# Three blocks in one kernel: where compression and the two attentions of the first block get their inputs

### What does this kernel compute?

```python
# compression: 63 overlapping windows of 32 tokens, an MLP over each, for keys and for values
blocks = (kv[:, blk] + pe).reshape(B, nc, CMP_LEN * 64)
kc = silu(blocks_k @ w_ck1) @ w_ck2          # w_ck1: 2048 x 256
vc = silu(blocks_v @ w_cv1) @ w_cv2
# sparse attention: 4 heads, 3 branches: all keys, a window of 512 keys, the 63 compressed keys
o = g0 * attend(q, kc, vc) + g1 * attend(q, k_slc, v_slc) + g2 * attend(q, k_win, v_win)
# differential attention: 4 heads, two softmaxes over half heads of 32
a = softmax(q1 @ k1.T) - lam * softmax(q2 @ k2.T);  o = a @ v
# before them: h = rms_norm(x) @ w_in; after them: mixers (retention, SSM, gating), then x = mix @ w_out
```

### What was edited?

- `WindowTiles` takes compression's windows and the first of its two first-layer weights into the room of `x`; SP issues their loads at the end of `rows1p`'s loads, and VectorE adds the position terms there. The second weight is loaded in `compress`.
- `SparseTiles` holds the sparse attention's tiles; they are zeroed and loaded in `compress`'s block, which copies its two results straight into them. The store to scratch and the load back are gone.
- `DiffTiles` lies in the room of `x`; GpSimd zeroes and loads it for heads 0 and 1 at the start of the sparse attention's block. The mixers' constants are loaded by GpSimd in the differential attention's block.
- The block `fetch` is gone. The heads of both attentions are unrolled in place of the hardware loop.
- `x` is loaded again from `xT` in `mixers`, two chunks of 512 KB at each of the steps 3 to 6.

```diff
-def attention(core, name, iters, steps, loads, ahead=1):
+def attention(core, name, iters, steps, loads, begun, ahead=1, following=None, constants=None):
...
-        def rounds(eng, body):
-            with eng.Fori(0, iters // 2) as j:
-                for p in range(2):
-                    body(j * 2 + p, j, p)
+        def rounds(body, done=0):
+            for it in range(done, iters):
+                body(it, it // 2, it % 2)
...
+            begun.wait(pe)
+            rounds(body)
...
+            if following:
+                following.load(pool)
+            if constants:
+                constants.load(pool)
+            rounds(load, 2)
...
-def fetch(core, pairs, padded=(), ahead=None):
...
+class WindowTiles:
+    def __init__(self, core, ctx, x):
+        chunks = x[:, 0:4, :].rearrange("p k t -> p (k t)")
+        self.w1 = chunks.rearrange("p (l f) -> p l f", l=HALF_BLK)
+        self.kv = [x[:, 4 + i, :] for i in range(2)]
+        self.blk = [x[:, 6 + i, 0:HALF_BLK * NCMP].rearrange("p (l n) -> p l n", l=HALF_BLK) for i in range(2)]
...
+class SparseTiles:
...
+    def clear(self, v):
+        for tile in self.padded:
+            self.core.nc.vector.memset(tile[:, :], 0.0).then_inc(self.core.sem("cmp_cleared"), 1)
+    def load(self, sp):
+        sp.wait_ge(self.core.sem("cmp_cleared"), len(self.padded))
+        for to, of in self.pairs():
+            sp.dma_start(to, of).then_inc(self.core.sem("fetched"), 16)
...
+def compress(core, windows, nsa):
...
+                sp.dma_start(w1[1][half, :, :], d["nsa_w1"][1][:, ls, :]).then_inc(weighed[1], 16)
+            for i in range(2):
+                sp.dma_start(w2[i][:, :, :], d["nsa_w2"][i]).then_inc(weighed[1], 16)
+            nsa.load(sp)
...
-            for i in range(2):
-                sp.wait_ge(done, i + 1)
-                sp.dma_start(d["cmp_kT"][:, :] if i == 0 else d["cmp_v"][:, :], out[i][:, :]).then_inc(stored, 16)
-            sp.wait_ge(stored, 32)
...
+                to = nsa.kT["cmp"] if i == 0 else nsa.val["cmp"]
+                nc.vector.tensor_copy(to[0:m, 0:n], core.acc[4 + i][0:m, 0:n]).then_inc(done, 1)
...
+class DiffTiles:
+    def __init__(self, core, ctx, x):
+        self.q = [[x[:, 2 * p + i, :] for i in range(2)] for p in range(2)]
+        self.k = [[x[:, 4 + 2 * p + i, :] for i in range(2)] for p in range(2)]
...
+    def load(self, pool):
+        for tile in tiles:
+            self.core.nc.gpsimd.memset(tile, 0.0).then_inc(cleared, 1)
+        pool.wait_ge(cleared, len(tiles))
+        for to, of in [(self.late[:, :], self.core.d["mask_late"][:, :]), *self.head(0, 0), *self.head(1, 1)]:
+            pool.dma_start(to, of).then_inc(self.core.sem("diff_loaded"), 16)
...
 class ShortConvolution:   # runs beside rows1p
+        self.late.wait(sp, "scaled", KC)
+        self.windows.load(sp)
         sp.wait_ge(stored, 16 * self.CHUNKS)
...
+        self.windows.add(v)
...
 def mixers(core, c, high, low, x):
+                    for k in (2 * t - 6, 2 * t - 5) if 3 <= t < 7 else ():
+                        sp.dma_start(x[:, k, :], d["xT"][:, k, :]).then_inc(core.sem(f"x_in_{k}"), 16)
+                for k in range(KC):
+                    sp.wait_ge(core.sem(f"x_in_{k}"), 32)
```

More of the change, by code:

```diff
@@ L921, in body @@
                         sp.dma_start(part, result[k % 2][i * size:(i + 1) * size, :]).then_inc(sem[f"result_stored_{k % 2}"], 16)
-            rounds(sp, body)
+            rounds(body)
             for b in range(2):
@@ L930, in body @@
                 nl = len(loads(0, p))
-                pe.wait_ge(sem[f"att_loaded_{p}"], j * (16 * nl) + (at[f"att_loaded_{p}"] + 16 * nl))
+                if j:
+                    pe.wait_ge(sem[f"att_loaded_{p}"], at[f"att_loaded_{p}"] + 16 * nl * j)
                 def scores(k):
@@ L973, in body @@
                 mix(n - 1)
-            rounds(pe, body)
+            begun.wait(pe)
+            rounds(body)
         def take(eng, st, it, k, g):
@@ L1016, in body @@
                         take(nc.scalar, st, it, k, 1)
-            rounds(a, body)
+            rounds(body)
         @block.vector
@@ L1094, in body @@
                 results(n - 1)
-            rounds(v, body)
+            begun.wait(v)
+            rounds(body)
         @block.gpsimd
@@ L1103, in load @@
                     pool.dma_start(to, of).then_inc(sem[f"att_loaded_{p}"], 16)
-            rounds(pool, load)
+            if following:
[3 more added lines that the diff above has]
+            rounds(load, 2)
     nl = len(loads(0, 0))
-    total_by = {"att_loaded_0": 8 * nl * iters, "att_loaded_1": 8 * nl * iters, "scores": n * iters,
+    total_by = {"att_loaded_0": 8 * nl * (iters - 2), "att_loaded_1": 8 * nl * (iters - 2), "scores": n * iters,
                 "row_max": n * iters, "probs": n * iters, "mixed": n * iters, "result": n * iters,
@@ L1151, in compress, with add @@
-def compress(core):
+HALF_BLK = 16
+class WindowTiles:
+    def __init__(self, core, ctx, x):
+        self.core = core
+        chunks = x[:, 0:4, :].rearrange("p k t -> p (k t)")
+        self.w1 = chunks.rearrange("p (l f) -> p l f", l=HALF_BLK)
+        self.kv = [x[:, 4 + i, :] for i in range(2)]
+        self.blk = [x[:, 6 + i, 0:HALF_BLK * NCMP].rearrange("p (l n) -> p l n", l=HALF_BLK) for i in range(2)]
+        self.pe = [ctx.enter_context(core.nc.sbuf_tensor(f"cmp_pe{i}", [P, HALF_BLK], F32)) for i in range(2)]
+    def load(self, sp):
+        d, loaded, weighed = self.core.d, self.core.sem("cmp_loaded"), self.core.sem("cmp_weighed_0")
+        for i in range(2):
+            for h in range(2):
+                half, ls = slice(HD * h, HD * (h + 1)), slice(HALF_BLK * h, HALF_BLK * (h + 1))
+                sp.dma_start(self.kv[i][half, 0:NCMP * HALF_BLK], d["cols1"][KCMP + HD * i:KCMP + HD * (i + 1),
+                                                                            HALF_BLK * h:HALF_BLK * (h + NCMP)]).then_inc(loaded, 16)
+                sp.dma_start(self.pe[i][half, :], d["nsa_pe"][i][:, ls]).then_inc(loaded, 16)
+        for h in range(2):
+            sp.dma_start(self.w1[HD * h:HD * (h + 1), :, :], d["nsa_w1"][0][:, HALF_BLK * h:HALF_BLK * (h + 1), :]).then_inc(weighed, 16)
+    def add(self, v):
+        v.wait_ge(self.core.sem("cmp_loaded"), 16 * 8)
+        for i in range(2):
+            view = self.kv[i][:, 0:NCMP * HALF_BLK].rearrange("d (n l) -> d l n", l=HALF_BLK)
+            of = self.pe[i][:, :].unsqueeze(2).to_broadcast([P, HALF_BLK, NCMP])
+            self.core.nc.vector.tensor_tensor(self.blk[i], view, of, ALU.add).then_inc(self.core.sem("cmp_windows"), 1)
@@ new lines, with __init__, head, pairs @@
+class SparseTiles:
+    def __init__(self, core, ctx):
+        self.core = core
+        sb = lambda n, s: ctx.enter_context(core.nc.sbuf_tensor(n, s, F32))
+        self.kT = {b: sb(f"nsa_k_{b}", [P, SEQ]) for b in ("slc", "win")}
+        self.kT["cmp"] = sb("nsa_k_cmp", [P, P])
+        self.val = {b: sb(f"nsa_v_{b}", [P, NT, HD]) for b in ("slc", "win")}
+        self.val["cmp"] = sb("nsa_v_cmp", [P, HD])
+        self.late, self.early = sb("nsa_late", [P, P]), sb("nsa_early", [P, P])
+        self.unseen = sb("nsa_unseen", [P, NT, P])
+        self.valid = sb("nsa_valid", [P, 1])
+        self.q = [sb(f"nsa_q{p}", [P, SEQ]) for p in range(2)]
+        self.padded = [self.kT["slc"], self.q[0], self.kT["win"], self.kT["cmp"], self.val["cmp"], self.q[1]]
+    def head(self, it, p):
+        d = self.core.d
+        return [(self.q[p][0:HD, :], d["cols1"][ds(it * HD + NQ, HD), :]), (self.q[p][HD:HD + 1, :], d["nsa_slope"][ds(it, 1), :])]
+    def pairs(self):
+        d, kT, val = self.core.d, self.kT, self.val
+        cols, rows = d["cols1"], d["rows1"]
+        return [*self.head(0, 0),
+                (kT["slc"][0:HD, :], cols[KSLC:KSLC + HD, :]), (kT["slc"][HD:HD + 1, :], d["position"][:, :]),
+                (self.late[:, :], d["mask_late"][:, :]),
+                (val["slc"][:, :, :], rows[:, VSLC:VSLC + HD].rearrange("(t p) e -> p t e", p=P)),
+                (kT["win"][0:HD, :], cols[KWIN:KWIN + HD, :]), (kT["win"][HD:HD + 1, :], d["position"][:, :]),
+                (val["win"][:, :, :], rows[:, VWIN:VWIN + HD].rearrange("(t p) e -> p t e", p=P)),
+                (self.early[:, :], d["mask_early"][:, :]), (kT["cmp"][HD:HD + 1, :], d["centre"][:, :]),
+                (self.unseen[:, :, :], d["mask_unseen"][:, :, :]), (self.valid[:, :], d["has_compressed"][:, :]),
+                *self.head(1, 1)]
+    def clear(self, v):
+        for tile in self.padded:
+            self.core.nc.vector.memset(tile[:, :], 0.0).then_inc(self.core.sem("cmp_cleared"), 1)
+    def load(self, sp):
+        sp.wait_ge(self.core.sem("cmp_cleared"), len(self.padded))
+        for to, of in self.pairs():
+            sp.dma_start(to, of).then_inc(self.core.sem("fetched"), 16)
+    def wait(self, eng):
+        eng.wait_ge(self.core.sem("fetched"), 16 * len(self.pairs()))
@@ L1153, in compress @@
```

(116 more changed lines are left out.)

### What did one profiled run look like?

The page is one execution under the profiler, slowest core; times in us unless marked ns, Lnnn a source line. Parts: engine busy times, 40 slices in busy tenths (PEclk is TensorE's granted clock), DMA queues, the critical chain, the costliest instruction groups (busy, mean ns, idle before and its releaser), DMA issues. The chain is left out here.

```text
span 4714.5 us, 55607 instructions
## 1 busy us (share of the span) xinstructions
PE 4271.3 (91%) x21558; PEld 3505.4 (74%) x21558; DVE 1893.1 (40%) x3298; ACT 1342.0 (28%) x2358; POOL 1140.6 (24%) x555
## 2 busy tenths in 40 slices
PE   8998797877996888689999999999999999977897
PEld 6887675766674888567888886888788888856676
DVE  3021565671487665255235334000033333346433
ACT  3120232341322444322000103112243444443112
POOL 2220001052152666222222221221111111122323
PEclk9998898978997999899999999999999999978899
DMA  3233101041442110121111112332333334266422
GB/s 123 101 143 91 33 17 43 22 139 45 156 148 97 39 41 19 51 100 45 45 54 45 49 41 78 121 135 86 104 94 92 93 109 109 61 208 191 163 78 92
DMA packets 279789, 413.05 MB, mean 88 GB/s; under 512 B 53109, under 2 KB 188150, under 8 KB 273658
## 3 DMA queue, kind: packets, MB, share of 16 engines
q1 hardware_dynamic: 224250, 310.02, 21.4%
q10 hardware_dynamic: 53104, 94.92, 5.4%
q0 software_dynamic: 2192, 4.80, 0.4%
HBM read 286.18 MB, written 123.47 MB: 87 GB/s over the span
## 5 line engine op out<-in xcount | busy, mean ns | idle before, releaser
L163 POOL TENSOR_TENSOR weights_wlow<-weights_raw,weights_whigh 128x1024 fp32r<-128x1024 f32 (+1 forms) x236 | 695.9, 2970 | 2444.5 <-ACT weights_whigh L154 2444.5
L154 ACT ACTIVATE weights_whigh<-weights_raw 128x1024 fp32r<-128x1024 f32 (+1 forms) x236 | 266.2, 1162 | 1176.5 <-PE acc L313 791.0
L313 PE MATMUL acc<-h_high_half,weights_whigh 128*128 128x512 f32 x1408 | 553.7, 393 | 25.0 <-POOL weights_wlow L163 21.2
L313 PE MATMUL acc<-h_high_half,weights_wlow 128*128 128x512 f32 x1408 | 550.4, 391 | 0.0
L313 PE MATMUL acc<-h_low_half,weights_whigh 128*128 128x512 f32 x1408 | 550.4, 391 | 0.0
L313 PEld LDWEIGHTS acc<-h_high_half,weights_whigh 128*128 128x128 f32 x1408 | 265.9, 189 | 89.8 <-POOL weights_wlow L163 22.5
L3524 PE MATMUL acc<-h_high_half,weights_whigh 128*128 128x512 f32 x768 | 331.3, 431 | 0.0
L313 PEld LDWEIGHTS acc<-h_low_half,weights_whigh 128*128 128x128 f32 x1408 | 265.9, 189 | 55.8
L313 PEld LDWEIGHTS acc<-h_high_half,weights_wlow 128*128 128x128 f32 x1408 | 265.9, 189 | 55.7 <-issue 1.0
L3524 PE MATMUL acc<-h_low_half,weights_whigh 128*128 128x512 f32 x768 | 302.2, 393 | 0.0
L3524 PE MATMUL acc<-h_high_half,weights_wlow 128*128 128x512 f32 x768 | 300.8, 392 | 0.0
(11 more groups left out here) (536 smaller groups left out, 8174.2 us busy)
## 6 DMA issues: line engine op xcount, KB each, us to landing
weights_raw<-w_cols SPq DMA_DIRECT2D x94, 512.0 KB, 5.0
weights_raw<-w_ff SPq DMA_DIRECT2D x64, 512.0 KB, 3.8
weights_raw<-w_rows SPq DMA_DIRECT2D x30, 1024.0 KB, 7.1
att<-gated_result_sb SPq DMA_DIRECT2D x96, 130.0 KB, 2.2
merge_o_sb<-att SPq DMA_DIRECT2D x24, 520.0 KB, 6.7
rows<-norm_square ACTq DMA_DIRECT2D x48, 256.0 KB, 2.1
weights_raw<-w_out SPq DMA_DIRECT2D x24, 512.0 KB, 3.8
cols<-first_out ACTq DMA_DIRECT2D x40, 256.0 KB, 2.0
```

Of the source, the lines that this page charges most:

```text
L154: self.core.nc.scalar.activation(high[p][:, half * (KC // 2):(half + 1) * (KC // 2), :], raw[half], ACT.Copy).then_inc(self.core.sem("roun ...
L163: self.core.nc.gpsimd.tensor_tensor(low[p][:, hs, :], raw[half], high[p][:, hs, :].bitcast(F32), ALU.subtract).then_inc(self.core.sem("wei ...
L313: mm = nc.tensor.matmul(core.acc[b][:, :], wt[p][:, k, c * P:(c + 1) * P], h[:, k, half * HALF:(half + 1) * HALF], start=first, stop=final)
```

### How fast was the old version?

| | us |
|---|---|
| median of 3 runs (lowest, highest) | 4715.8 (4712.6, 4719.3) |
| the profiled execution, its own time | 4716.2 |
| span of its trace | 4714.5 |
| TensorE matmul busy (PE) | 4271.3 (91%) |
| TensorE weight load busy (PEld) | 3505.4 (74%) |
| VectorE (DVE) | 1893.1 (40%) |
| ScalarE (ACT) | 1342.0 (28%) |
| GpSimd (POOL) | 1140.6 (24%) |
| granted TensorE clock, mean share of full speed | 0.95 |

### Did it help?

The kernel now needs 1.4% less time.

| | before | after |
|---|---|---|
| median of 4 runs (lowest, highest), us | 4715.2 (4712.6, 4719.3) | 4651.9 (4647.4, 4655.0) |
| span of the profiled execution, us | 4714.5 | 4648.0 |
| TensorE matmul busy, us | 4271.3 | 4284.1 |
| granted TensorE clock, mean | 0.950 | 0.957 |

The changed kernel takes 0.9864 of the time (95% interval 0.9847 to 0.9881), 63.2 us less. TensorE is busy 12.8 us longer than before on the same 21558 matmuls, although less of its time is spent at the low clock. That is the first sign that something beside the waits changed.

What follows compares the result with a forecast made beforehand. The prediction took TensorE to set the pace through the first block. Handovers 58 us plus loop turns 7 us minus added work 2 us gave 63 us less, so 4653 us, with a range of 4635 to 4672.

Steps and rivals of the forecast that it cites:

- The handovers: Before compression, sparse and differential attention: TensorE's 73.6 us of input waits shrink to about 5 us each, 58 us less.
- The hardware loop: At the loop's one turn in each attention: unrolling saves about 3.5 us, twice, so 7 us.
- Compression's own length: The compression stage itself, between its handovers: expected to run as long as before.
- The added work: GpSimd's memsets and loads beside the sparse attention, and 4 MB read again in the mixers: 2 us lost in all.
- The feared way to a slower kernel: Chunks of x ahead of the mixers' inputs, and memsets beside VectorE, stall every step: 4730 us; chance of slower 0.02.

### Why the prediction came out right in its total, and which of its steps were off

The prediction was 4653 us, and 4651.9 us were measured. The main cause is the one it named: TensorE no longer waits for inputs at three handovers. The waits of 22.5, 22.6 and 28.5 us became 4.0, 0.6 and 3.0 us, 66.0 us less (66.2 us from the last matmul of one stage to the first of the next), of a span that shrank by 66.5 us. With the differential attention's tiles zeroed and loaded at its start again and all else as changed, its wait was 23.2 us and not 3.0, and the kernel took 4669.7 us, 17.8 us more; the other two handovers were not put back in a run. That the total came within 1.1 us is luck: it hid two steps that missed and a third thing that no step had.

- **The handovers** were put at 58 us, with 5 us left at each for the last eviction and store, the change of block and the first instructions. They gave 66.2 us. The 5 us was read from the end of the product `rows1p`, ahead of compression, and there it was nearly right (4.0 us left). Ahead of the differential attention 3.0 us were left. Compression ends with a copy on chip and no store, and 0.6 us were left ahead of the sparse attention.
- **The hardware loop**, unrolled, was put at 3.5 us in each of two attentions, because one attention's turn was taken for the other's and only TensorE's idle time there was priced, not the low clock. The sparse attention gained 12.4 us (221.2 us before, 208.8 after), the differential attention none (183.2 and 183.3 us). With the loop put back in the sparse attention alone the stage took 221.3 us and the kernel 4664.4 us, 12.5 us more: a gap of 3.95 us at the turn in which VectorE waits for nothing that the profile shows ("issue"), and the granted clock at its lower level for 13.7 us around it (577.0 to 590.6 us) and for 6.8 us at the change of head before it. Unrolled, the clock stays at 1.00 through all changes of head. The clock fell 4 us before the gap, so the gap is not what lowered it. In the differential attention of the kernel before, the stretch that holds the turn shows no such gap:

```profile
842.00:848.00 6.00, 5.36 (x32) 4.01 (x32) 4.26 (x15) 1.96 (x7) 4.83 (x9) 1.00 0.56 129
```

  TensorE is busy 5.36 of 6 us at a clock of 1.00. A row of this attention would have shown it ahead of time; only the sparse one's was read. The Trainium skill, in "Runtime: NRT & Kernel Launch", section "Instruction fetch mechanics", says that a taken branch whose target is not in the window of pages at hand makes the engine fetch it before it goes on. The sparse attention's turn fits that: VectorE stood 3.80 us on issue in the kernel before, and inside its gap the queue for instructions moved 8 KB, ended 1.8 us before VectorE went on (612.9 and 614.7 us; with the loop put back, 582.1 and 583.9). At the differential one's turn, at 842.1 us, no such transfer runs up to 848.5 us and VectorE does not stand on issue; why the two differ was not tested.
- **Compression's own length**, expected to stay, did (0.4 us).
- **The added work** was put at 2 us. The mixers lost 0.8 us with `x` read again at a DMA share of up to 0.66, and the memsets beside the sparse attention show nowhere in its length. The feared way to a slower kernel, a stall in every step of the mixers by the loads of `x`, did not come: TensorE's waits for VectorE there are as before (14.9 us and 12.5 us, against 14.8 and 12.5).
- **The dense products** were in no term of the sum. They run from the same lines, and yet slower: the 128x512 matmuls came every 233.4 ns and not every 226.7, `rows1p` ended 11.4 us later, and the second group of dense products, after the mixers, lost 2.8 us more. The diff puts two tiles of 64 bytes between `h` and the weights. With those two tiles allotted ahead of `h`, so that the distance from `h_high` to the first `weights_whigh` was 73728 bytes again, the pace was 226.7 ns and the kernel took 4636.6 us, 15.3 us less than the changed kernel. With 128 unused bytes put between the same tiles of the kernel before in the first group and 64 in the second, it took 4730.8 us beside 4718.4, at 232.3 to 233.4 ns.

So the sum was 58 + 7 - 2 = 63 us, and the marks give 66.2 + 12.4 + 0.4 - 0.1 - 0.8 - 11.4 - 2.8 + 2.6 = 66.5 us. About 15 us that the prediction left out on the good side in its own terms and 14 us of slower products on the bad side cancelled. The change as meant is worth near 80 us (81.8 us less than the kernel before, with the two tiles ahead of `h`); its tiles' order gives some 15 back. The last 2.6 us come from stages that the change does not touch, and no run explains them; the 4 runs of the changed kernel lie 7.6 us apart.

### What carries over to other kernels?

Where an engine that sets the pace waits for inputs at a change of stage, load them a stage earlier into room that is dead by then; what remains is the change of block, 0.6 us here with no store before it, 3.0 and 4.0 us with one. When a change moves or adds tiles, compare the spacing of the dense matmuls in both traces even where the code is the same: 64 bytes between two operands cost 3% of the pace here, and an order of allotment that keeps small tiles out from between them costs nothing. Price a loop's turn from a row of that very loop, with the low clock around it, and not from a sister loop.

### What did the runs show of the hardware that was not expected?

TensorE's pace in a stream of 128x512 matmuls with a new stationary operand each depends on how its two operands lie to each other in on-chip memory. At a distance of 73728 bytes a partition between the first tiles the spacing was 226.7 ns (both groups of the kernel before, with `h` behind the weights in one and ahead of them in the other, and both groups with the position tiles ahead of `h`); with 64 or 128 bytes more it was 232.3 to 233.4 ns, all at a granted clock of 1.00. It is not that one distance alone: in the third block's first products, where summing the tiles gives 32768 bytes, all six traces have 226.7 ns. The same addresses gave 232.3 ns in one run and 233.4 in another, so the slower pace has a spread of its own and the faster one hardly any. Which distances keep the faster pace was not measured beyond these, and neither was the mechanism.

The Trainium skill, in "TensorE: Matmul & The Clock Gate", section "Step-by-step: what each phase is for", says that loading the next weights takes no read bandwidth from the running matmul, as each has a port of its own. Here the place of one operand against the other alone moved the pace by 3%, so in these streams the two reads are not independent of each other's addresses; what ties them no run shows, and where the two differ, the measurement decides.
